# Moving four of the six adaLN vectors from the opening into the second even projection

**Profiler page.** The page is one execution under the profiler, slowest core; times in us unless marked ns, Lnnn a source line. Parts: engine busy times, 40 slices in busy tenths (PEclk is TensorE's granted clock), DMA queues, the critical chain, the costliest instruction groups (busy, mean ns, idle before and its releaser), DMA issues. The chain is left out here.

```text
span 4067.3 us, 47550 instructions
## 1 busy us (share of the span) xinstructions
PE 3669.2 (90%) x18126; PEld 2921.5 (72%) x18126; DVE 1900.8 (47%) x2729; ACT 1187.5 (29%) x2088; POOL 167.0 (4%) x141
## 2 busy tenths in 40 slices
PE   9779789697989999999979797899699889999999
PEld 2567667586778888888858586566466678888887
DVE  2565365586654444444464364333244363333333
ACT  2443233464431111111135455233122252111111
POOL 0200010000120000000001000000000020000000
PEclk9889899898999999999989898899899899999999
DMA  8344453432322222222123445232343331111112
GB/s 301 132 158 147 128 117 84 106 90 81 96 64 65 64 66 68 58 62 63 55 89 136 166 126 142 56 70 47 79 93 87 91 104 50 44 44 49 47 56 68
DMA packets 438704, 371.21 MB, mean 91 GB/s; under 512 B 103301, under 2 KB 382613, under 8 KB 433429
## 3 DMA queue, kind: packets, MB, share of 16 engines
q1 hardware_dynamic: 438549, 369.13, 31.9%
HBM read 281.39 MB, written 87.69 MB: 91 GB/s over the span
## 5 line engine op out<-in xcount | busy, mean ns | idle before, releaser
L1922 DVE SCALAR_TENSOR_TENSOR xT<-ps,mods,xT 128x1024 f32<-128x1024 f32 x192 | 189.4, 1014 | 421.0 <-PE ps L2136 421.0
L2136 PE MATMUL ps<-e_gh,e_w2h 128*128 128x512 f32 x1280 | 355.3, 375 | 5.9 <-DVE e_w2l L2374 3.6
L2136 PE MATMUL ps<-e_gl,e_w2h 128*128 128x512 f32 x1280 | 351.4, 372 | 0.0
L2136 PE MATMUL ps<-e_gh,e_w2l 128*128 128x512 f32 x1280 | 351.2, 372 | 0.0
L2136 PE MATMUL ps<-e_hh,e_w1h 128*128 128x512 f32 (+1 forms) x1200 | 328.8, 372 | 7.2 <-DVE e_w1l L2374 7.2
L2136 PE MATMUL ps<-e_hl,e_w1h 128*128 128x512 f32 (+1 forms) x1200 | 328.4, 371 | 0.0
L2136 PE MATMUL ps<-e_hh,e_w1l 128*128 128x512 f32 (+1 forms) x1200 | 328.0, 371 | 0.0
L2422 DVE TENSOR_TENSOR e_plain<-e_plain 128x1280 f32<-128x1280 f32 (+1 forms) x64 | 87.0, 1359 | 502.2 <-ACT e_plain L2289 502.2
L2289 ACT ACTIVATE e_plain<-ps 128x1280 f32<-128x1280 f32 (+1 forms) x64 | 72.7, 1135 | 774.7 <-PE ps L2136 762.1
L2136 PEld LDWEIGHTS ps<-e_gh,e_w2h 128*128 128x128 f32 x1280 | 223.9, 189 | 55.0 <-DVE e_gl L2426 8.0
L2136 PEld LDWEIGHTS ps<-e_gl,e_w2h 128*128 128x128 f32 x1280 | 225.2, 189 | 43.0
(11 more groups left out here) (327 smaller groups left out, 7273.1 us busy)
## 6 DMA issues: line engine op xcount, KB each, us to landing
e_raw<-in_mlp_w SPq DMA_DIRECT2D x64, 512.0 KB, 4.1
e_raw<-in_mlp_w SPq DMA_DIRECT2D x128, 256.0 KB, 3.0
aw<-in_ada_w SPq DMA_DIRECT2D x12, 2048.0 KB, 8.6
e_raw<-in_w_out SPq DMA_DIRECT2D x48, 512.0 KB, 3.7
rstd<-in_ada_w SPq DMA_DIRECT2D x64, 384.0 KB, 3.3
qkC<-pc_stage SPq DMA_DIRECT2D x72, 192.0 KB, 2.6
hT<-pa_hb SPq DMA_DIRECT2D x10, 1024.0 KB, 5.4
qkA<-pa_stage SPq DMA_DIRECT2D x20, 512.0 KB, 3.2
```

The source lines that it names most:

```text
L1922: ins = k.nc.vector.scalar_tensor_tensor(out=x, in0=ps, scalar=k.mods[:, layer, gate, bass.ds(n, 1), w], in1=x, op0=ALU.mult, op1=ALU.add)
L2136: mm = pe.matmul(k.ps[:, SB * (e % 2) + b, 0:n], w[:, e % 2, f], m[:, f, c0:c0 + n], start=(f == 0 and x == 0), stop=(f == nf - 1 and x == 2))
```

**Old kernel.**

- median of three runs: 4070.07 us
- the profiled execution: time, span: 4069.27 us, 4067.3 us
- TensorE matmul busy: 3669.2 us (90%)
- VectorE busy: 1900.8 us (47%)
- ScalarE busy: 1187.5 us (29%)
- GpSimd busy: 167.0 us (4%)
- mean granted TensorE clock: 0.948 of full

**Computes.**

```python
for layer in range(DEPTH):
    mod_l = (silu(c) @ ada_w[layer] + ada_b[layer])[:, None, :]       # 1024 -> 6 * 1024
    mod_c = (silu(c_ctx) @ ada_w[layer] + ada_b[layer])[None, None, :]
    sh1, sc1, g1, sh2, sc2, g2 = jnp.split(mod_l, 6, axis=-1)
    h_l = modulate(x, norm1_g[layer], sh1, sc1)        # rmsnorm(x) * g * (1 + sc) + sh
    ...
    o_l, o_c = even_mixer(h_l @ ev_w_in[i], h_c @ ev_w_in[i], ...)    # or odd_mixer
    x = x + g1 * (o_l @ w_out[layer])
    x = x + g2 * sq_relu_mlp(modulate(x, norm2_g[layer], sh2, sc2), mlp_w1[layer], mlp_w2[layer])
    ...                                                # the same for the context tokens
```

**Patch.** The opening computes only the vectors 0 and 1 of layer 0, as four halves, loads all of x after the first half's weights, and leaves the sums of the squares in PSUM without root or reciprocal. pa takes the roots from those sums, as pd did, and in both the reciprocal is now taken per token tile (128 columns) and not in three pieces of 512, 512 and 256 ahead of the first tile. pb gets the other four vectors: 64 slices of weights (128 x 512, 256 KB) come through its six raw buffers from its third job on, VectorE multiplies each by the two columns of silu(c) and adds into two accumulators, and per group of eight slices TensorE sums over the partitions with a column of ones (eight matmuls) and VectorE adds the bias.

```diff
--- before.py
+++ after.py
@@ -39,6 +39,7 @@
 FF = 4 * D_MODEL
 FFC = 512
 NEXT_BANK = 5
+OPENING_VECTORS = 2
 MLA_HEADS, MLA_QK, MLA_NOPE, MLA_ROPE, MLA_V = 8, 96, 64, 32, 64
 MLA_QL, MLA_KVL = 512, 256
 NA_HEADS, NA_COLS, NA_ROWS = 8, 16, 8
@@ -179,13 +180,13 @@
 
     nc, i = k.nc, k.ins
     names = ("consts rows rowsT cols ones neg e1 inv silu sh xin0 xin1 xin2 xin3 xTd xcpA xcpD "
-             "aw0 aw1 aw2 ada rowcp colT modd m0 sq acc sum root")
+             "aw0 aw1 aw2 ada rowcp colT modd m0 sq acc sum")
     with k.phases.phase("open", names) as s, ExitStack() as st:
         def sb(name, shape, dt=F32):
             return st.enter_context(nc.sbuf_tensor(name, shape, dt))
         HALF = D_MODEL // 2
         HF = HALF // P
-        N_HALVES = 6 * D_MODEL // HALF
+        N_HALVES = OPENING_VECTORS * D_MODEL // HALF
         XB, WB = 4, 3
         rows = sb("rows", [48, P])
         brows = sb("brows", [96, P])
@@ -203,11 +204,11 @@
         TB, CB, AB = 0, 4, 6
         xin_sem, aw_sem = (s.xin0, s.xin1, s.xin2, s.xin3), (s.aw0, s.aw1, s.aw2)
 
-        steps = [("x", t) for t in range(XB)]
-        for n in range(N_HALVES):
-            steps += [("ada", n)] + [("x", t) for t in (XB + 2 * n, XB + 2 * n + 1) if t < NT]
-
-        X_DONE, SUM_AT = 3, 8
+        steps = [("x", t) for t in range(XB)] + [("ada", 0)] + [("x", t) for t in range(XB, NT)] + [("ada", n) for n in range(1, N_HALVES)]
+
+        def squared_at(n):
+
+            return range((n - 1) * KT // (N_HALVES - 1), n * KT // (N_HALVES - 1)) if n else ()
 
         with nc.Block() as block:
             @block.sync
@@ -280,9 +281,8 @@
                         ada(n)
                         if n:
                             turn_rows(n - 1)
-                        if n == SUM_AT:
-                            sums()
                 turn_rows(N_HALVES - 1)
+                sums()
 
             @block.scalar
             def _(act):
@@ -297,12 +297,6 @@
                         act.wait_ge(s.acc, f - 1)
                     nc.scalar.activation(sq[:, f % 2], k.xT[:, f], ACT.Square).then_inc(s.sq, 1)
 
-                def roots():
-                    act.wait_ge(s.sum, 1)
-                    for c, (c0, n) in enumerate(chunks):
-                        nc.scalar.activation(k.rstd[:, c0:c0 + n], k.ps[:, TB + c, 0:n], ACT.Sqrt, bias=k.eps[:],
-                                             scale=1.0 / D_MODEL).then_inc(s.root, 1)
-
                 def rows_out(n):
                     act.wait_ge(s.ada, n + 1)
                     if n >= 2:
@@ -315,12 +309,9 @@
                         nc.scalar.copy(k.xT[:, 0:4, n * P:(n + 1) * P],
                                        k.ps[:, TB + 2 * (n % 2), :].rearrange("p (f q) -> p f q", q=P)).then_inc(s.xcpA, 1)
                     else:
-                        if X_DONE <= n < X_DONE + KT // 2:
-                            squares(2 * (n - X_DONE))
-                            squares(2 * (n - X_DONE) + 1)
+                        for f in squared_at(n):
+                            squares(f)
                         rows_out(n)
-                        if n == SUM_AT:
-                            roots()
 
             @block.vector
             def _(dve):
@@ -352,11 +343,6 @@
                         dve.wait_ge(s.acc, f)
                         nc.vector.tensor_tensor(acc[:], acc[:], sq[:, f % 2], ALU.add).then_inc(s.acc, 1)
 
-                def inverses():
-                    for c, (c0, n) in enumerate(chunks):
-                        dve.wait_ge(s.root, c + 1)
-                        nc.vector.reciprocal(k.rstd[:, c0:c0 + n], k.rstd[:, c0:c0 + n])
-
                 def modulation(n):
                     j, f0 = n // 2, (n % 2) * HF
                     dve.wait_ge(s.colT, n + 1)
@@ -379,13 +365,10 @@
                         nc.vector.tensor_copy(k.xT[:, 4:8, n * P:(n + 1) * P],
                                               k.ps[:, TB + 2 * (n % 2) + 1, :].rearrange("p (f q) -> p f q", q=P)).then_inc(s.xcpD, 1)
                     else:
-                        if X_DONE <= n < X_DONE + KT // 2:
-                            accumulate(2 * (n - X_DONE))
-                            accumulate(2 * (n - X_DONE) + 1)
                         if n:
                             modulation(n - 1)
-                        if n == SUM_AT:
-                            inverses()
+                        for f in squared_at(n):
+                            accumulate(f)
                 modulation(N_HALVES - 1)
 
 
@@ -407,7 +390,7 @@
         self.rope, self.dst, self.base, self.v, self.v_dst, self.latents = rope, dst, base, v, v_dst, latents
 
 
-def project(k, name, layer, w_in, col0, n_cols, units, keeps_h, sums_at=None):
+def project(k, name, layer, w_in, col0, n_cols, units, keeps_h, sums_at=None, vectors=None):
 
 
     nc = k.nc
@@ -424,6 +407,8 @@
     ropes = any(units[j].rope for j in hu)
     slices = [(j, f) for j in range(U) for f in range(KT)]
     RAW, LAG, MB, TB = 6, 2, 4, 4
+    NW, GC, AB = len(slices), 512, 7
+    NA = 0 if vectors is None else (6 - vectors) * D_MODEL // GC * KT
     v_width = max(u.v for u in units)
 
     def turned_after(n):
@@ -433,7 +418,7 @@
     rest = [n for n in head_jobs if n + LAG >= N]
 
     names = ("gains scaled ropec base fmod ht h hs0 hs1 hl0 hl1 wr0 wr1 wr2 wr3 wr4 wr5 whi wlo mm sq red y root ri u w yf hi lo "
-             "tr tc qd0 qd1 vc vd0 vd1 tab std rec")
+             "tr tc qd0 qd1 vc vd0 vd1 tab std rec aacc asum modd scaled2")
     with k.phases.phase(name, names) as s, ExitStack() as st:
         def sb(nm, shape, dt=F32):
             return st.enter_context(nc.sbuf_tensor(f"{name}_{nm}", shape, dt))
@@ -451,8 +436,24 @@
         rope = sb("rope", [P, 2, NT, HD]) if ropes else None
         turns = {j: sb(f"turns{j}", [P, 2, NT, HD]) for j in hu if ropes}
         w_dram = w_in.rearrange("(f p) n -> f p n", p=P)
+        if NA:
+            a_acc = [k.rstd[:, 0:2 * GC].rearrange("p (w n) -> p w n", w=2), sb("aacc", [P, 2, GC])[:]]
+            a_dram = k.ins["ada_w"][layer].rearrange("(k p) (g n) -> g k p n", p=P, n=GC)
+            g0 = vectors * D_MODEL // GC
         h_dram = k.hT[layer].rearrange("t p a f q -> t p (a f q)")
         wr = (s.wr0, s.wr1, s.wr2, s.wr3, s.wr4, s.wr5)
+
+        def slices_by(n):
+
+            return min(NA, max(0, n - 2) * NA // (N - 6))
+
+        def slices_at(n):
+
+            return range(slices_by(n), slices_by(n + 1))
+
+        def groups_at(n):
+
+            return range(slices_by(n) // KT, slices_by(n + 1) // KT)
         hs, hl, qd, vd = (s.hs0, s.hs1), (s.hl0, s.hl1), (s.qd0, s.qd1), (s.vd0, s.vd1)
 
         def h_tile(t):
@@ -482,6 +483,14 @@
                     t, u, x = jobs[n][0], units[jobs[n][1]], nth_value[n]
                     sp.wait_ge(s.vc, x + 1)
                     sp.dma_start(u.v_dst[t * P:(t + 1) * P], vst[:, x % 2, 0:u.v]).then_inc(vd[x % 2], 16)
+
+                def fetch_vectors(a):
+                    x = NW + a
+                    if a < RAW:
+                        sp.wait_ge(s.wlo, x - RAW + 1)
+                    else:
+                        sp.wait_ge(s.aacc, 2 * (a - RAW + 1))
+                    sp.dma_start(raw[:, x % RAW, 0:GC], a_dram[g0 + a // KT, a % KT]).then_inc(wr[x % RAW], 16)
 
                 if not keeps_h:
                     fetch_h(0)
@@ -502,6 +511,8 @@
                         store_h(t)
                     if not keeps_h and n == last_of[t] and t + 2 < NT:
                         fetch_h(t + 2)
+                    for a in range(min(NA, slices_by(n) + RAW) if n else 0, min(NA, slices_by(n + 1) + RAW)):
+                        fetch_vectors(a)
                     for m in turned_after(n):
                         store_heads(m)
                     if units[j].v:
@@ -550,10 +561,22 @@
                                        qh[:, x % 2, g].rearrange("p a d -> p (a d)"), k.identr[:], start=True, stop=True)
                     mm.then_inc(s.tr, 1)
 
+                def vector_sums(g):
+                    pe.wait_ge(s.aacc, 2 * (g + 1) * KT)
+                    if g:
+                        pe.wait_ge(s.modd, g)
+                    for c in range(GC // P):
+                        for w in range(2):
+                            mm = pe.matmul(k.ps[:, AB, 2 * c + w:2 * c + w + 1], a_acc[g % 2][:, w, c * P:(c + 1) * P], k.ones[:, 0:1],
+                                           start=True, stop=True)
+                    mm.then_inc(s.asum, 1)
+
                 for n in range(N):
                     products(n)
                     for m in turned_after(n):
                         turn(m)
+                    for g in groups_at(n - 2) if n >= 2 else ():
+                        vector_sums(g)
                 for m in rest:
                     turn(m)
 
@@ -689,13 +712,47 @@
                     dve.wait_ge(s.u, 2 * me)
```

(53 more changed lines are left out.)

**Outcome.** The edit hardly moved the run time (-0.23%).

The changed kernel takes 4063.61 us (median of 20 runs, 4053.82 to 4070.93), the kernel before in the same comparison 4073.54 us (20 runs, 4065.29 to 4080.84). The ratio is 0.9977, with a 95% interval of 0.9969 to 0.9984: about 10 us faster, where 18.5 were forecast.

A forecast was written before the change was run, and what follows sets the result against it. The order of the loads was taken to hold the opening, and VectorE to limit the second projection. The terms, -45 + 15 + 7 + 4.5 = -18.5 us, gave 4052 us as likeliest, range 4036 to 4068.

The forecast's parts named there:

- The second projection: In pb, VectorE becomes the limit: about 18 us a tile against 15 for eight tiles, partly absorbed by four banks: +15 us.
- The price of a slice: In pb, a 512-wide VectorE operation takes about 0.72 us by the slope of its operations, or 11 us a tile.
- The opening: Before pa: four halves instead of twelve, held by the order of loads; first GpSimd product near 71 us, 45 us saved.
- The first projection: In pa, where VectorE and ScalarE take turns, a 128-wide reciprocal adds about 0.85 us to most tiles: +7 us.
- The odd projection: In pd, the per-tile reciprocal costs the same as in pa, but the first tile comes 2.5 us earlier: +4.5 us.
- The strongest way to the other side: In pb, slices cost half as much again, the stage grows by 55 us, kernel 4092 us; chance of slower 0.08.

**Why the forecast of the direction was right and the size too large.**

The forecast was a gain of 18.5 us, from 4070 to 4052 us, by four terms: 45 us saved in the opening, 15 lost in the second projection, 7 in the first, 4.5 in the odd one. The measured gain is 9.9 us (4073.54 to 4063.61, ratio 0.9977, interval 0.9969 to 0.9984). The main cause of this small gain is that VectorE became the limit of the second projection: that stage grew from 165.4 to 188.4 us and so gave back 23.0 of the 40.5 us that the opening had won; the first projection gave back another 5.1 and the odd one 0.5. With the four moved vectors left out the stage was 165.6 us and the kernel 4042.86 us against 4071.15. Of the four terms two came out less favourable than forecast, by 4.5 us (opening) and 8.0 (second projection), and two more favourable, by 1.9 (first) and 4.0 (odd). That the total missed by less than the first two together is luck.

**The second projection: mechanism right, size wrong by 8 us. This is the step that failed.** The forecast reckoned a tile at 18 us instead of 15, for eight tiles, which is 24 us, and then took 9 off because TensorE can run ahead of VectorE by four PSUM banks. The tile was right: two groups of turns (the matmuls that transpose the finished heads) of the same kind stand at 401.80 and 419.58 us in TensorE's timeline, 17.8 us apart, with 16.53 us of VectorE's work between. The 9 us taken off were wrong. Eight times 2.8 us is 22.4, and 23.0 were lost. Banks let TensorE be ahead, they take no work from the slower engine. Nor could it get four jobs ahead: in its own order stand the turn of two jobs ago, which waits for VectorE's low part, and the column sums, which wait for the adds of two jobs ago. When VectorE ended its last adds, at 443.0 us, TensorE's last product started 10.5 us later, at 453.5. Three jobs, a tile of 15 us, follow the one with the last adds, so TensorE was about 4.5 us ahead: one small lead in the whole stage. With the low part of the heads made earlier by VectorE, TensorE no longer waited before the turns, and the stage was 188.1 us: the wait had only moved to the column sums.

TensorE's timeline of the changed kernel shows the pace (start us, duration; in brackets the idle time and who ended it):

```profile
401.80 1.11 PE L560 MATMUL ps<-identr_sb,pb_qh 128*128 128x128 f32 x8 [0.63 <-DVE pb_qh L681]
...
419.58 1.11 PE L560 MATMUL ps<-identr_sb,pb_qh 128*128 128x128 f32 x8 [0.81 <-DVE pb_qh L681]
```

**That VectorE and not TensorE was the limit** had to be tried, since both looked full: in the windows of 17.8 us TensorE was busy for 17.0 and VectorE for 16.5. VectorE's waits for ScalarE's squares fell from 71.7 us to 8.4, and none of its listed waits was for a load. With TensorE's column sums cut from eight small matmuls to one per group the stage stayed at 189.5 us. With half of VectorE's adds left out, and all loads and column sums kept, it fell to 179.8 us, and no further, because there TensorE's own new work takes over: the column sums, 16 recorded passes in 1.89 us per group, eight groups, together with the 165.4 us of before. The forecast had no price for these sums. It did no harm to the total, because the times of two engines that work side by side do not add; the larger one counts. But it hid that only 8.6 us could be won back by cheaper adds.

**The price of a slice.** The forecast took 0.72 us for a multiply-add of 512 columns, by the slope from the 768-wide ones (1.01 us). VectorE's plain operations on two tensors (957 ns at 768 columns, 691 at 512) give 0.744 by that slope, and 0.746 was measured. The sixteen operations of a tile added 10.4 us of busy time (16.53 against 6.09), where 11 had been reckoned, since two of them are plain multiplications of 0.48 us. The Trainium skill gives in "VectorE: DVE Perf Modes", section "The TRN2 errata", the time of a plain fp32 addition of two tensors as (N + 151)/0.96 ns, which is 691 ns for 512 columns. The trace agrees for the plain operations (691 ns); the multiply-add of two tensors and a scalar is 55 ns longer.

**The opening: right in kind, 4.5 us too much.** The forecast put the first GpSimd product at 71 us; it came at 75.6, and at 76.2 to 77.9 in four other traces with this opening. The loads came as forecast: the last three of the four half vectors (halves 1 to 3) were asked for at 27.9 us, behind the last x tiles, and TensorE began half 1 at 38.4 us. What was missed is TensorE's clock. While it waited for the loads from 33.7 to 38.4 us it did nothing, and the granted clock was then 0.50 of full up to 44 us, 0.94 from 44 to 46 us and full behind that, so the half took 9.9 us where 7.0 had been assumed, and the column sums of the norm took 4.0 us behind another pause where they had taken 2.4 before. These two are 4.5 us. The rows of the timeline of the changed kernel (start us, duration):

```profile
38.37 9.93 PE L259 MATMUL ps<-aw,sil 128*2 128x512 f32 x16 [4.70 <-DMA aw<-in_ada_w]
...
48.57 7.03 PE L259 MATMUL ps<-aw,sil 128*2 128x512 f32 x16
...
68.28 4.02 PE L274 MATMUL ps<-n_acc,ones_sb 128*128 128x512 f32 x6 [1.02 <-DVE n_acc L344]
```

The windows in half 1 (length, then busy time of TensorE, its weight loads, VectorE, ScalarE and GpSimd, granted clock, share and GB/s of the memory channels):

```profile
42.00:44.00 2.00, 2.00 (x3) 0.25 (x2) 0.00 (x0) 0.00 (x0) 0.00 (x0) 0.50 1.05 388
...
46.00:48.20 2.20, 2.20 (x6) 0.33 (x4) 0.00 (x0) 0.00 (x0) 0.00 (x0) 1.00 0.65 239
48.60:55.50 6.90, 6.90 (x17) 1.24 (x16) 2.39 (x3) 2.86 (x3) 0.00 (x0) 1.00 0.00 0
```

With the loads of halves 1 and 2 put ahead of the last x tiles the pause was shorter, half 1 took 7.9 us, and the first product came at 72.7 us, 2.9 earlier. So the forecast was right that the order of the loads matters, and too strong in that it alone holds the opening; what holds the rest was not varied. Of the clock the Trainium skill says in "TensorE: Matmul & The Clock Gate", section "Part 1: The HAM clock gate", that the array gets either 1.2 or 2.4 GHz, by how busy it has been. The trace agrees: half 1 begins at 0.50 of the full clock and ends at 1.00, and half 2, without a pause ahead of it, runs at 1.00 throughout.

**The first projection: right in mechanism, 1.9 us too dear.** Forecast +7 us, measured +5.1 against the kernel before (174.7 against 169.6 us), and 7.9 us back when the reciprocals were taken ahead of the first tile again (166.8 us). Each tile's reciprocal was to cost 0.85 us of a chain in which VectorE and ScalarE take turns. It took 0.945 us, and the products of GpSimd, which mark the tiles, stood 15.06 to 15.10 us apart where they had been 14.20 to 14.24: about 0.85 us in each of seven tiles, 6.0 in all. The first tile was 0.8 us shorter (34.9 against 35.7) and hides the rest. With the reciprocals ahead of the first tile again the later tiles were 14.3 us and the first one 32.2.

**The odd projection: too dear.** Forecast +4.5 us. From the roots of its sums to the last head written out it took 195.8 us after and 195.2 before: +0.5 us. It gained 2.4 us at its first tile and lost 2.9 over the rest, not 7. TensorE waited for nothing there from 2150 to 2290 us in either trace, so a slower VectorE found slack; the forecast had carried the price over from the first projection without looking.

**The strongest way to the other side** was that the slices cost half as much again and the stage grew by 55 us. It did not happen; an operation of a slice cost 0.746 us, 4% more than forecast, and the stage grew by 23.0 us.

**What stays open.** Behind the second projection single executions differ by several microseconds in stages whose program was not changed: the window attention, from its first load to its last product with the keys, took 226.9 us in the trace before, 234.6 in the one after, and 226.2 to 231.9 in those of the experiments. The traces show where most of this arises. GpSimd copies a bias table there for 7.0 us once its load has landed, and a VectorE operation that comes meanwhile, 0.29 us alone, ends only with the copy. Before, it came 4.2 us into the copy:

```profile
500.33 7.02 POOL L1174 COPY ab_pad_wide<-ab_pad_rows 120x8192 f32<-120x8192 f32 x1 [26.84 <-DMA ab_pad_rows<-in_na_rpb]
...
504.49 2.93 DVE L1596 TENSOR_SCALAR ab_diag<-ident_sb,ab_nm 128x128 fp32r<-128x128 f32 x1
```

After, it came 0.3 us into it, and TensorE waited 7.1 us for the result:

```profile
488.75 7.01 POOL L1236 COPY ab_pad_wide<-ab_pad_rows 120x8192 f32<-120x8192 f32 x1 [27.24 <-DMA ab_pad_rows<-in_na_rpb]
...
489.02 6.82 DVE L1658 TENSOR_SCALAR ab_diag<-ident_sb,ab_nm 128x128 fp32r<-128x128 f32 x1
```

In the four traces in which the first such operation took 2.0 to 2.9 us the stage took 226.2 to 228.8 us, in the four in which it took 6.4 to 7.0 the stage took 229.9 to 234.6. Kernels with the four vectors in the second projection stand in both groups. Whether the change makes the long block likelier cannot be told from one trace of each kernel, and no run moved the copy. The rest is open: the trace of the changed kernel was 2.9 us ahead at the roots of the odd projection (2095.5 against 2098.4 us) and 1.6 behind at its end (span 4068.9 against 4067.3 us), though the changed kernel's median is lower.

**What to carry to other kernels.**

Work that is moved from its own stage into "idle" time of another engine is free only while that engine's sum over one period stays under the period: write down both sums (here 6.1 + 10.4 us and small waits for VectorE, 15.0 + 1.7 for TensorE, where 15.0 was the period) and take the larger as the new period. Buffers between two engines save no more than one lead, and only if no other in-order wait is shorter; don't take a discount for them from a rate. And before a second change goes into a stage (here the reciprocal per tile), ask whether its engine is in the chain that sets that stage: here the reciprocals ahead of the first tile were the cheaper form, by about 8 us of the first projection.

**What the runs showed of the hardware.**

- A column sum as a 128 x 128 fp32 stationary tile against one column of ones is not free: eight of them are recorded as 16 passes, 1.89 us in all, 0.12 us a pass. The number of columns hardly mattered: the median recorded pass of one column lasted 250 ns, that of eight columns 240. Eight groups added 14.4 us (179.8 against 165.4) to an engine that had been busy without a gap.
- A reciprocal of 128 columns took 945 ns, one of 512 columns 3.3 us: the cost per column is about 6 ns, against 1.04 ns for an addition (691 ns for 512 columns, 424 for 256).
- A VectorE operation of 0.68 us took 2.33 to 2.54 us when GpSimd's product of 2.4 us began just before it, and one of 0.29 us took 6.82 us beside a GpSimd copy of 7.01 us.
- A pause of 4.7 us of TensorE in the opening was followed by 5.6 us at a granted clock of 0.50 and a half vector of 9.93 us in place of 7.03.
